# Latent attention: other places for the query side, the new keys, the sums of squares and four weight transfers

## The diff under test

- SP sends w_ckr right behind the last dense unit, into 60.5 KB of the arena. The wait for all dense units stands ahead of w_dq, and both halves of w_uq come ahead of w_uk. `um`, a scratch of the feed-forward layer that lay at 60.5 KB, moves to 102.5 KB.
- `columns_high` copies all 8 chunks first and squares them in one instruction; the new `sum_squares` on VectorE adds the 8 chunks of squares in three halvings; `statistics` multiplies what is left by ones, 3 products instead of 24. In the second place VectorE adds all 8 residual chunks first and makes `hbT` behind them.
- The queries (products, copies, squares, norms) come ahead of the new keys on TensorE, ScalarE and VectorE, and in `MG`. The new keys' squares get three buffers (`knjunk`), the queries' two (`qjunk`). The two `rstd` chains of a query tile become one over 16 columns, with the rotary sums doubled first. VectorE sums the keys' squares after the last query copy (L1109), and POOL's first page loads wait for that (`kn_red, 3`).
- ScalarE's half of the `w_uk` split comes ahead of its absorbed-query copies, VectorE's half ahead of the prompt's scores; TensorE starts the sequences at `oTp_done, 6`.

```diff
-        um = area(60.5, 2, NTOK)
+        um = area(102.5, 2, NTOK)
...
-        qjunk = area(84.5, N_HEADS, D_NOPE + D_ROPE)
+        qjunk = [area(k, N_HEADS, D_NOPE + D_ROPE) for k in (84.5, 34)]
+        knjunk = [area(k, N_HEADS, D_NOPE) for k in (102.5, 52, 96.5)]
...
-            return area(W_KB + IT_SLOT[n] * 16, k, c)
+            return area(60.5 if n == IT_CK else W_KB + IT_SLOT[n] * 16, k, c)
...
+        group("q", 12, lambda i: (q_copied, i + 1))
         group("ckT", 3, lambda i: (ckT_done, i + 1))
         group("kn", 6, lambda i: (kn_sq, i + 1))
-        group("q", 12, lambda i: (q_copied, i + 1))
...
-            sp.wait_ge(unit_used, ND)
             for n, (src, k, c) in enumerate(items):
-                if n == IT_UQ:
+                if n == IT_DQ:
+                    sp.wait_ge(unit_used, ND)
+                if n == IT_WO:
                     sp.wait_ge(x_new, 24)
                     sp.dma_start(wuk[:, :, :], rows_of(w_uk, 0, 2)).then_inc(s_uk, 16)
-                if n == IT_WO:
...
             pool.wait_ge(qrT_done, 6)
+            pool.wait_ge(kn_red, 3)
             load_pages(0, 0)
...
                     A(out[:, n, :], xT[:, n, :], ACT.Copy, scale=G[:, col + n:col + n + 1]).then_inc(n_hi, 1)
-                    A(sq[:, n, :], xT[:, n, :], ACT.Square, scale=D_MODEL ** -0.5).then_inc(sq_done, 1)
+                A(sq[:, :, :], xT, ACT.Square, scale=D_MODEL ** -0.5).then_inc(sq_done, 1)
...
+                if n == 3:
+                    act.wait_ge(q_copied, o + 1)
+                    if t == 2:
+                        act.wait_ge(q_scaled, 1)
+                    A(qjunk[t % 2][R, :, :], Q[R, t, :, :], ACT.Square).then_inc(q_sq, 1)
...
-                if hf == 0 and t:
-                    act.wait_ge(kn_red, t)
-                A(kjunk[R, 4 * hf:4 * hf + 4, :], mla_bank(None, "kn", o)[R, :].rearrange("p (h d) -> p h d", h=4),
+                A(knjunk[t][R, 4 * hf:4 * hf + 4, :], mla_bank(None, "kn", o)[R, :].rearrange("p (h d) -> p h d", h=4),
                   ACT.Square).then_inc(kn_sq, 1)
...
+            act.wait_ge(kn_mm, 6)
+            act.wait_ge(w_used, IT_UQ + 1)
+            A(wukp[0], wuk, ACT.Copy).then_inc(wuk_hi, 1)
             for h in range(N_HEADS):
                 act.wait_ge(qa_mm, 2 * h + 1)
...
+            def sum_squares(s):
+
+                dve.wait_ge(sq_done, 2 * s - 1)
+                link(TT(sq[:, 0:4, :], sq[:, 0:4, :], sq[:, 4:8, :], ADD))
+                link(TT(sq[:, 0:2, :], sq[:, 0:2, :], sq[:, 2:4, :], ADD))
+                TT(sq[:, 0, :], sq[:, 0, :], sq[:, 1, :], ADD).then_inc(sq_done, 1)
...
             columns_low(15, xT[:, 7, :])
+            sum_squares(1)
             rms(1, 2)
...
-                RED(sqn[R, t, :], qjunk[R, :, 0:D_NOPE], AX, ADD)
-                link(RED(sqr[R, t, :], qjunk[R, :, D_NOPE:192], AX, ADD))
-                rstd(sqn[R, t, :], sqn[R, t, :], 1.0 / D_NOPE)
-                rstd(sqr[R, t, :], sqr[R, t, :], 1.0 / D_ROPE)
+                RED(sqr[R, t, :], qjunk[t % 2][R, :, D_NOPE:192], AX, ADD)
+                link(RED(sqn[R, t, :], qjunk[t % 2][R, :, 0:D_NOPE], AX, ADD))
+                link(TS(sqr[R, t, :], sqr[R, t, :], D_NOPE / D_ROPE, None, MUL))
+                rstd(st[R, SQN + 16 * t:SQN + 16 * t + 16], st[R, SQN + 16 * t:SQN + 16 * t + 16], 1.0 / D_NOPE)
...
+            dve.wait_ge(wuk_hi, 1)
+            TT(wukp[1], wuk, wukp[0].bitcast(f32), SUB).then_inc(wuk_lo, 1)
             dve.wait_ge(rb_done, 4)
...
-                    for k in range(KC):
-                        i = mm(bank[7][0:ROWS[t], STAT + t:STAT + t + 1], sq[:, k, tok(t)], triu[:, P - 1:P],
-                               start=(k == 0), stop=(k == KC - 1))
+                    i = mm(bank[7][0:ROWS[t], STAT + t:STAT + t + 1], sq[:, 0, tok(t)], triu[:, P - 1:P],
+                           start=True, stop=True)
...
-            pe.wait_ge(oTp_done, 8)
+            pe.wait_ge(oTp_done, 6)
```

More of the change, by code:

```diff
@@ L718, in _ @@
                 A(oT[:, h, 0:SEQ], bank[h % 8][:, 0:SEQ], ACT.Copy).then_inc(oTp_done, 1)
-            act.wait_ge(kn_mm, 6)
-            act.wait_ge(w_used, IT_UQ + 1)
-            A(wukp[0], wuk, ACT.Copy).then_inc(wuk_hi, 1)
             act.wait_ge(rb_done, 5)
@@ L1210, in seq_dve @@
                 assert not first or count[0] == seq_base + SEQ_LINKS
-            dve.wait_ge(wuk_hi, 1)
-            TT(wukp[1], wuk, wukp[0].bitcast(f32), SUB).then_inc(wuk_lo, 1)
             page_low(0, 0)
@@ L1590, in _ @@
                                 i.then_inc((g_mm, up_mm)[h], 1)
-                    statistics(8)
+                    statistics(2)
                 if f == 2:
@@ L1616, in _ @@
                 if it == IT_CK:
-                    statistics(16)
+                    statistics(4)
                 pe.wait_ge(done, 3)
@@ L1631, in _ @@
                 i.then_inc(cq_tr, 1)
+            pe.wait_ge(cqT_done, 3)
+            await_item(pe, IT_UQ)
+            await_item(pe, IT_UQ + 1)
+            for o in range(12):
+                t, n = o // 4, o % 4
+                b = mla_bank(pe, "q", o)
+                for k in range(3):
+                    i = mm(b[0:ROWS[t], 0:384], cqT[:, k, tok(t)], weights(IT_UQ + n // 2)[:, k, n % 2 * 384:(n % 2 + 1) * 384],
+                           start=(k == 0), stop=(k == 2))
+                i.then_inc(q_mm, 1)
+            pe.wait_ge(q_mm, 12)
+            pe.sem_inc(w_used, 2)
             pe.wait_ge(c_new, 3)
```

54 lines of the change are left out of this document (18 added, 36 removed).

## What the kernel has to compute

```
def rmsnorm(x, g): return x * rsqrt(mean(x * x, axis=-1) + EPS) * g

# layer 0
x = x + chunk_gmlp(x)                    # gated mixer, weights 1024 x 4096 and 2048 x 1024
x = x + dense_swiglu(rmsnorm(x, f_norm_g[0]))
# one latent for all keys and values
h  = rmsnorm(x, kv_norm_g)
c  = rmsnorm(h @ w_dkv, kv_lat_g)        # new latent rows, 256 wide
kr = rope(rmsnorm(h @ w_kr, kr_g), pos)
r  = rsqrt(mean((c @ w_uk) ** 2) + EPS)  # per key and head: the new keys' scale
# layer 1
cq = rmsnorm(rmsnorm(x, b_norm_g) @ w_dq, q_lat_g)
q  = cq @ w_uq                           # 8 heads x (128 + 64)
qn, qr = rmsnorm(q[:128], qn_g), rope(rmsnorm(q[128:], qr_g), pos)
q_abs = (qn * kn_g) @ w_uk.T             # absorbed queries, 256 wide
x = x + (softmax(scale * (q_abs @ c.T * r + qr @ kr.T)) @ c @ w_uv) @ w_o
x = x + moe_swiglu(rmsnorm(x, f_norm_g[1]))   # top 2 of 8 experts
```

## The kernel as it stood

| | us |
|---|---|
| median of 3 runs (lowest, highest) | 1943.01 (1942.67, 1944.66) |
| the profiled execution | 1949.89 |
| its span, first to last instruction | 1948.0 |
| TensorE busy in the span | 1809.2 (93%) |
| VectorE busy | 1260.2 (65%) |
| ScalarE busy | 957.2 (49%) |

### Its profile

How to read it: one execution, slowest core, us unless ns; L and a number is a source line. 1 busy time by engine, 2 the same in 40 slices (tenths; PEclk the granted TensorE clock), 3 DMA queues, 4 the chain that set the end, 5 groups by cost and what they waited for, 6 DMA issues and landing times.

```text
span 1948.0 us, 25068 instructions
## 1 busy us (share of the span) xinstructions
PE 1809.2 (93%) x8916; PEld 1473.1 (76%) x8916; DVE 1260.2 (65%) x1728; ACT 957.2 (49%) x1218; POOL 74.5 (4%) x141
## 2 busy tenths in 40 slices
PE   6999999999886799999889699999999999999997
PEld 4798999999544667777665478888888888888885
DVE  5467355542356555455550688988898988889895
ACT  4433333321133444333330366767676767686763
POOL 0000000000001101222100000000000000000000
PEclk9999999999896999989987799999999999999998
DMA  7442333431503000111101168989898989898983
GB/s 283 130 140 86 131 130 132 150 130 44 225 34 123 24 4 28 31 37 37 30 0 49 71 256 332 364 327 357 327 361 320 373 307 383 303 375 328 352 329 130
DMA packets 71469, 368.91 MB, mean 189 GB/s; under 512 B 8240, under 2 KB 18752, under 8 KB 34336
## 3 DMA queue, kind: packets, MB, share of 16 engines
q1 hardware_dynamic: 64256, 351.82, 47.9%
q0 software_dynamic: 5408, 11.43, 2.0%
q10 hardware_dynamic: 1728, 4.63, 0.6%
HBM read 365.61 MB, written 2.24 MB: 189 GB/s over the span
## 4 chain that ended last, share of the span: by engine, by line
PE 85%; DVE 8%; issue 3%; ACT 3%; DMA 1%; DVEq 0%; SPq 0%; ACTq 0%; PEldq 0%
PE bank L1459 22%; PE bank L1461 21%; PE bank L1460 21%; PE bank L1499 2%; PE bank L1614 2%; PE bank L1754 2%; PE bank L1866 1%; PE bank L1848 1%; DVE at_r L900 1%; PE bank L1874 1%; PE bank L1738 1%; PE bank L1796 1%; ACT at_r L793 1%; PE bank L1645 1%; PE bank L1443 1%
## 5 line engine op out<-in xcount | busy, mean ns | idle before, releaser
L1459 PE MATMUL bank<-at_r,at_r 128*128 128x512 f32 (+2 forms) x1968 | 720.5, 366 | 23.6 <-PE bank L1461 9.0
L1461 PE MATMUL bank<-at_r,at_r 128*128 128x512 f32 (+2 forms) x1968 | 707.8, 360 | 0.0
L1460 PE MATMUL bank<-at_r,at_r 128*128 128x512 f32 (+2 forms) x1968 | 707.2, 359 | 0.0
L1237 DVE TENSOR_TENSOR at_r<-at,at_r 128x2048 fp32r<-128x2048 f32 x264 | 597.0, 2289 | 73.3 <-ACT at_r L793 69.1
L793 ACT ACTIVATE at_r<-at 128x2048 fp32r<-128x2048 f32 x264 | 496.0, 1913 | 1.7 <-PE bank L1461 1.7
L1459 PEld LDWEIGHTS bank<-at_r,at_r 128*128 128x128 f32 (+1 forms) x1968 | 368.8, 187 | 81.7 <-issue 17.6
L1461 PEld LDWEIGHTS bank<-at_r,at_r 128*128 128x128 f32 (+1 forms) x1968 | 368.6, 187 | 51.4
L1460 PEld LDWEIGHTS bank<-at_r,at_r 128*128 128x128 f32 (+1 forms) x1968 | 369.4, 188 | 46.9
L900 DVE TENSOR_TENSOR at_r<-at,at_r 128x2048 fp32r<-128x2048 f32 x57 | 130.3, 2289 | 104.5 <-ACT at_r L553 104.4
L553 ACT ACTIVATE at_r<-at 128x2048 fp32r<-128x2048 f32 x57 | 108.9, 1912 | 132.9 <-PE bank L1461 93.5
L1180 DVE TENSOR_REDUCE sks<-at 128x8 f32<-128x1024 f32 x64 | 78.1, 1220 | 108.2 <-ACT at L746 108.2
(11 more groups left out here) (304 smaller groups left out, 1598.0 us busy)
## 6 DMA issues: line engine op xcount, KB each, us to landing
at<-in_m_un SPq DMA_DIRECT2D x264, 1024.0 KB, 4.8
at<-in_d_gu SPq DMA_DIRECT2D x22, 1024.0 KB, 4.9
at<-in_w_in SPq DMA_DIRECT2D x16, 1024.0 KB, 6.1
at<-in_d_down SPq DMA_DIRECT2D x11, 1024.0 KB, 4.9
at<-in_w_out SPq DMA_DIRECT2D x8, 1024.0 KB, 5.0
at<-in_c_lat POOLq DMA_DIRECT2D x64, 128.0 KB, 2.3
at<-in_w_o SPq DMA_DIRECT2D x2, 2048.0 KB, 15.2
at<-in_w_uq SPq DMA_DIRECT2D x2, 1152.0 KB, 14.3
```

The costliest lines, as they stand in the source:

```text
L1237: TT(low_part[raw_slot[q]], raw[raw_slot[q]], high_part[hi_slot[q]].bitcast(f32), SUB).then_inc(u_lo, 1)
L1459: mm(out, xh, wh, start=first, stop=False)
L1460: mm(out, xh, wl, start=False, stop=False)
L1461: return mm(out, xl, wh, start=False, stop=last)
```

## Forecast, written ahead of the run

TensorE was taken as the bound, idle and slow between 487 and 606 us, largely behind VectorE's query norms. Savings of 3.6 + 36.0 + 6.7 = 46.3 us off the 1943.0 us median gave 1896.7; range 1889 to 1908.

## Measured

Run time went down by 2.3%.

The changed kernel takes 1898.41 us (median of 4 runs, 1898.10 to 1900.38) beside 1943.65 for the kernel before (1942.67 to 1944.66): 0.9769 of its time, 95% interval 0.9752 to 0.9786, so 45.2 us less. The forecast was 1897.0, with a range of 1889 to 1908. The profiled execution took 1900.38 us with a span of 1898.7; in the profiled executions the difference is 49.3 us of span, since that of before was 6.2 us above its median and that of after 2.0.

What follows compares the result with a forecast made beforehand.

Steps and rivals of the forecast that it cites:

- Part 1: Before the w_ckr products: weights sent beside dense units end TensorE's idle and low clock there, 8.8 us saved.
- Part 2: Sums of squares on VectorE, 3 one-column products instead of 24: 5.6 us after w_ckr, 3.6 in the first feed-forward unit.
- The open point: Clock after the 2 us pause at the first feed-forward site: up to 1.4 us gained or 2 lost, taken as 0.
- Part 3: VectorE's chain from the statistics to the last query latent: unchanged at 24.3 us, ending 14.4 us earlier.
- Part 4: Queries ahead of new keys, with shorter query tiles on VectorE: another 21.6 us saved from 526.0 on.
- Rival (a): New-key products on TensorE become the bound instead of VectorE's third tile: 36 us saved, 1907; chance 0.12.
- The reductions: Moved sums of the new keys' squares on VectorE, ahead of its absorbed-query copies: 5.9 us on the path.
- Part 5: Before the first sample sequence: key weights split elsewhere save 4.7 us, with 2 more of clock, 6.7 together.
- (b): Clock stays low from the queries on, through short TensorE pauses: 15 us saved, 1928; chance 0.04.
- (d): Slower: clock falls at the first site and stays low through the feed-forward stage, up to 2019 us; chance 0.04.
- (c): Gap at 676 stays because something other than the split was late: 6.7 us less saved, 1903.4; chance 0.08.
- (e): w_ckr still held in SP's queue and query Squares still waiting for norms: 34 us saved, 1909; chance 0.02.

Runs made afterwards that it cites:

- experiment 1: Changed kernel with w_ckr sent late again, after the last dense unit has been used, into its old place: 1908.05 us.
- experiment 2: Changed kernel with 24 one-column products at both places again, squares chunk by chunk on ScalarE, no sums on VectorE: 1907.07 us.
- experiment 8: Changed kernel with the first place's three one-column products moved behind the gate half of feed-forward unit f = 1: 1896.70 us.
- experiment 9: Changed kernel with 14 useless products in TensorE's pauses ahead of the queries, residual-transpose banks freed by their own copy: 1895.69 us.
- experiment 5: Changed kernel with two Newton chains per query tile again instead of one: 1907.08 us.
- experiment 7: Changed kernel with the first two of the six new-key products done twice, 8 more TensorE instructions: 1903.02 us.
- Experiment 3: Changed kernel with new keys ahead of the queries again, square buffers and single Newton chain kept: 1910.36 us.
- experiment 11: Kernel of experiment 10 plus residual-transpose banks freed by their own copy and ScalarE taking ten of sixteen absorbed-query copies: 1889.46 us.
- experiment 4: Changed kernel with both halves of the w_uk split late again and sequences started at eight prompt outputs: 1905.97 us.
- experiment 10: Kernel of experiment 8 with one Newton chain for all key latents and the new key's rotation behind the query latent: 1895.95 us.
- experiment 6: Changed kernel with one buffer for the query squares again, each Square waiting for the norm of the tile before: 1905.89 us.

## Looking back

### Why the prediction was right, step by step

- **The number.** The working foresaw 46.3 us; the parts gave 47.8 in the traces and the medians 45.2. Carrying a saving read from one execution, 6.2 us above its median, over to the medians brought an error of 2.6, and the parts one of 1.5 the other way. The mechanism is as foreseen in the main; that the forecast lies within 1.4 us is in part luck.
- **What bounds the kernel.** Right. Every stretch that was shortened came out at the end of the span, and the expert stage took what it was given.
- **Part 1**, 8.8 us: the idle and the clock of the earlier trace rows went, and experiment 1 gives 9.6 to 9.9, of which 8.7 are at these products. Sending the weights beside dense units cost nothing that shows: from the products that spread the first factors (255.49 and 250.40) to the end of the dense layer it is 231.9 us before and 231.8 after.
- **Part 2**, 5.6 and 3.6: 9.2 foreseen, 8.7 measured by experiment 2. At the first place the sum was right for the reason given: idle of 1.80 us (2 foreseen), and a clock that fell as it had before. The open point, taken at 0, was settled by experiment 8: with the pause gone the clock stays up, and 3.2 us more are saved in the trace.
- **Part 3**, unchanged: VectorE's chain from the statistics to the last query latent takes 24.2 us (496.62 to 520.78) against 24.3.
- **Part 4**, 21.6: 23.0 came. Tiles of 9.35 us were 9.33; the queries lost 1.7 us to the low clock (2.5 taken, and experiment 9 shows why they lose it); from the third tile to the absorbed queries it was 4.1 us, not 5.0. The keys ended at 559.38 and the third tile at about 560.5, 1.1 us apart against 0.8 foreseen. What was wrong is the meaning of that difference. The prediction read it as room; experiments 5 and 7 show that a delay of either side comes out whole or nearly so (3.6 us of 3.6 and 5.5 of 5.8), since VectorE's copies need both its own third tile and TensorE's transposes behind the keys. Rival (a) was thus nearer than 0.12 says: it was not ahead, but level.
- **The reductions**, 5.9 us on the path by the working: that was the term with the weakest ground. Experiment 3, in which they are away, did not end sooner, and experiment 11, in which other copies make way for them, gained at most 1.5 us there. TensorE's 32 products alone need 9.1 us, so the reductions cost the stop of 1.24 us and little more, not 5.9. VectorE's pairs of copies begin 0.47 us apart (from 570.32 to 572.18) and not the 0.64 taken, so VectorE alone would have been done near 574.0; the end was set by TensorE's last products behind the stop. That the stretch from 564.58 to 575.71 came out at 11.1 us (11.0 foreseen) is luck.
- **Part 5**, 4.7 and 2.0 of clock: 5.1, and 2.0 in the first twelve sample products; 7.6 by experiment 4.
- **Rivals.** (b) The clock was 1.00 from 525 to 576 through pauses of up to 1.24 us, so it did not stay low. The Trainium skill ("TensorE: Matmul & The Clock Gate", section A second HAM failure mode: psum-queue depth-cycling) tells of a clock that swings under small pauses between groups; this trace does not agree with it for these groups. The row that the prediction held against (b) was weak evidence, with 0.33 us of idle in 32; this one has 3.8 in 51. And just behind it, among the prompt's small products, the clock did fall (0.50 from 588 to 591), so (b) was wrong for these groups and not for every one. (d) The clock fell at the first site, 0.50 from 242 to 244, and was back by 245. (c) and (e) fell to experiment 4 and to SP's rows.

The experiments undo the parts one at a time, and their sum is more than the gain: within part 4 the order is worth 12.5, the single chain 6.8 and the second buffer 8.1 us by the traces, 27.4 against 23.0. Each undone alone makes TensorE wait long enough to lose clock too, and that share is counted more than once. How much of each is clock was not separated in full. The three buffers of the keys' squares were not undone by themselves.

### What to carry to other kernels

Where two engines end a stage together, a difference of a us between their ends is not room: ask who needs both, and add a little work on either side to see whether it comes out whole. Of a buffer that makes an instruction wait, count what is queued behind that instruction on its engine; here this was worth more than the wait itself. A pause of TensorE can cost its length and then some us at half speed, so a wait that is covered or shortened (experiments 8 and 10) can pay twice.

### What the runs showed of the hardware

- In groups of 48 one-column products, with the engine counted as busy throughout, the granted clock fell to 0.50; it happened at both places in experiment 2. With 6 such products between full ones (experiment 8) it stayed at 1.00.
- A pause of TensorE of 1.80 us, with 0.91 us of one-column products behind it, was followed by about 3 us at 0.50. Pauses of 1.14 and 1.24 us among the new-key and absorbed-query products were not. One of 1.28 us among the prompt's products was in most traces, and in those of experiments 1, 3 and 6 was not, so the length of a pause does not tell by itself.
- VectorE's additions over 1280, 640 and 320 columns took 1.49, 0.82 and 0.49 us, and ScalarE's Square over 2560 columns 2.32, in place of the 1.5, 0.8, 0.5 and 2.3 worked out.
